# The last weight rows of a two-block transformer kernel: two of them asked for in slices of eight partitions

## The chip, the cores and the metric

The kernel runs on one core of one Trainium2 chip. A core has TensorE (PE), which multiplies matrices out of the on-chip memory of 128 partitions (SBUF) into the accumulators (PSUM); VectorE (DVE), ScalarE (ACT) and GpSimd (POOL), which work on tiles; and SyncE (SP), which here does nothing but ask for transfers. Transfers between the chip's main memory and SBUF run on 16 DMA engines of the core. The metric is device time in microseconds (us), less is better; the time of a kernel is the median of several executions. The profile is of one execution.

## The reference

Two transformer blocks over 256 tokens of width 1024, in float32. The first has dilated attention and an RWKV-7 recurrence, the second a Hyena convolution, differential attention and a mixture of 16 experts. Only the experts matter here:

```
def _expert_choice_ffn(h, w_router, w_gate, w_up, w_down):
    cap = EC_CAPACITY_FACTOR * L // N_EXPERTS            # 32 tokens for each of 16 experts
    aff = softmax(h @ w_router)
    g, idx = lax.top_k(aff.transpose(2, 0, 1), cap)
    xin = h[bi, idx]
    def expert(args):
        xe, wg, wu, wd = args
        a = xe @ wg                                      # [32, 1024] @ [1024, 2816]
        u = xe @ wu
        return (silu(a) * u) @ wd                        # [32, 2816] @ [2816, 1024]
    out = lax.map(expert, (xin, w_gate, w_up, w_down)) * g
    return zeros_like(h).at[bi, idx].add(out)
...
return _rmsnorm(x, final_norm_g)
```

The three weight matrices of an expert are 11.5 MB each; all 48 are 554 MB, and each is used once.

## The kernel before, in words

**Where weights lie.** The expert weights are one long sequence of 384 "rows", 24 for an expert: 8 of `w_gate`, 8 of `w_up`, 8 of `w_down`. A row is 2816 numbers (`FF`, 11,264 bytes) in each of the 128 partitions, 1.44 MB. SBUF holds 18 of them in a ring: row r lies in place r mod 18 (`spot`, L283). A row can be overwritten when PE has used the one 18 before it.

**How they are asked for.** `sizes` (L290 to L297) cuts the sequence into 138 transfers of up to four rows. The last eight rows, those of expert 15's `w_down`, are cut finer: seven single rows (`[FF] * 7`, rows 376 to 382) and row 383 in two pieces. SP's program (`expert_rows`, L498, called at L511 and L514) asks for them in this order. Before each it waits until the semaphore `piece_used` says that the place is free; for the rows at the end that means that PE is through the last rows of expert 14's `w_down` or the first of expert 15's `w_gate`. Each transfer counts up one of twelve semaphores `arrived` (transfer n has number n mod 12) by 16 when all of it is there.

**How they are used.** `arrive(pos)` (L1500) makes PE wait for the transfers up to a place of the sequence, in order. `product` (L1514) multiplies 32 tokens with one gate or up row (L1522). ACT and DVE work out silu(a) * u (L858, L2200 to L2208), and L1572 multiplies with the down rows as they come, 22 blocks of 1024 columns. After the last expert L1533 adds the results to their tokens, and DVE, ACT, POOL and SP normalise and store (L2223 to L2258, L518). SP has nothing else to do between the last weight row and the output.

**Other transfers named here.** ACT asks for five small loads at the very start, on a queue of its own (q10 in the profile): parts of 128, 128, 32, 32 and 24 partitions (L600 to L604). POOL loads an attention bias in pieces that go to 64 partitions each, 0 to 63 or 64 to 127:

```
pool.dma_start(bias[o:o + 64, r // 2, :, 0:T], src).then_inc(S["bias_in"], 16)          # L543
pool.dma_start(bias[o:o + 64, r // 2, :, c0:c0 + 64], src).then_inc(S["bias_in"], 16)   # L547
```

Of the kernel before, what the change touches and what calls it, by code (L numbers as in the profile page):

```python
# [11 lines left out]
P = 128  # L12
# [115 lines left out]
def program(nc, A, out):  # L128
    ctx = ExitStack()
    with ctx:  # L130
        def sem(name):
            return ctx.enter_context(nc.semaphore(name))
# [6 lines left out]
        def region(off, *shape):  # L139

            n = 1
            for s in shape:
                n *= s
            x = arena[:, off:off + n]
            if len(shape) == 2:
                x = x.rearrange("p (a b) -> p a b", a=shape[0])
            elif len(shape) == 3:
                x = x.rearrange("p (a b c) -> p a b c", a=shape[0], b=shape[1])
            elif len(shape) == 4:
                x = x.rearrange("p (a b c d) -> p a b c d", a=shape[0], b=shape[1], c=shape[2])  # L150
            return x
# [131 lines left out]
        def spot(pos):  # L283

            return home[pos % RINGF // FF] + pos % FF
# [5 lines left out]
        while sum(sizes) < (24 * E - 8) * FF:  # L291
            row = sum(sizes) // FF
            n = 1
# [3 lines left out]
        sizes += [FF] * 7 + [1792, D]  # L297
        starts = list(itertools.accumulate(sizes, initial=0))
        loads = list(zip(starts, sizes))
        NA = 12  # L300
        assert starts[-1] == E * 3 * MAT and len(first_rows) < NA
        assert all(spot(a + n - 1) == spot(a) + n - 1 and a // MAT == (a + n - 1) // MAT for a, n in loads)
        assert all(starts[n + NA] + sizes[n + NA] - RINGF >= starts[n] + sizes[n] for n in range(len(loads) - NA))
        marks = []
# [6 lines left out]
        def used_at(pos):  # L311

            return 1 + sum(m < pos for m in marks)
# [47 lines left out]
        for name in ["r_in", "n3_tr", "n3_evac", "n3_evac2", "r_mm", "r_neg", "r_exp", "aff_ready", "aff_tr", "rank_ready",  # L361
                     "rank_tr", "rs_ready", "ohot_ready", "x_gather", "xc_ready", "og_ready", "o_tr", "oc_ready", "piece_used",
                     "g_expd", "h_ready", "y3_sb", "sc_mm", "acc_done", "sq3_sum", "gain_done", "out_right", "g_scaled", "y3b_sb", "out_ready"]:
            S[name] = sem(name)
        arrived = [sem(f"load{i}_in") for i in range(NA)]
        wload = [sem(f"wload{i}") for i in range(NB)]
# [43 lines left out]
        def load(pos, n):  # L410

            e, m, c = pos // (3 * MAT), pos % (3 * MAT) // MAT, pos % MAT
            return experts[m][e * P:e * P + P, c:c + n]
# [61 lines left out]
        @block.sync  # L475
        def _(sp):
            for a in range(TT):
                sp.dma_start(xres[:, a, :], A["x"][a * P:a * P + P, :]).then_inc(S[f"xin{a}"], 16)
            for n, (name, src) in enumerate(blocks[:-1]):
                if n >= NB:  # L480
                    count, value = released[blocks[n - NB][0]]
                    sp.wait_ge(count, value)
                if name[0:2] == "up":
                    dst = wb_up[(n + 1) % NB]
                else:
                    dst = wb[(n + 1) % NB][:, :, 0:src.shape[2]]
                sp.dma_start(dst, src).then_inc(wload[(n + 1) % NB], 16)
                if n == 1:
                    sp.dma_start(lowW, A["low_up"]).then_inc(S["more_params"], 16)
                    sp.dma_start(csq[:, 256:1346], A["c_square"][:, 256:1346]).then_inc(S["more_params"], 16)  # L490

            def second_out(n, name, src):

                count, value = released[blocks[n - NB][0]]
                sp.wait_ge(count, value)
                sp.dma_start(wb[(n + 1) % NB], src).then_inc(wload[(n + 1) % NB], 16)

            def expert_rows(n):  # L498

                pos, size = loads[n]  # L500
                sp.dma_start(region(spot(pos), size), load(pos, size)).then_inc(arrived[n % NA], 16)

            first_waits = (("m_tr", 2, "z_done", 2), ("p2_ready", N2, "m_tr", 2), ("o2_mm", 8, "o2_mm", 8), ("x2_mm", 3, "x2_mm", 3),
                           ("x2_mm", 5, "x2_mm", 5), ("p2_ready", N2, "m_tr", 2), ("x2_mm", 5, "sq_sum", 15), ("m2_tr", 2, "m2_tr", 2))
            for n in first_order:
                if n == 1:
                    second_out(len(blocks) - 1, *blocks[-1])
                one, value, other, value2 = first_waits[n]
                sp.wait_ge(S[one], value)
                sp.wait_ge(S[other], value2)  # L510
                expert_rows(n)  # L511
            for n in range(len(first_rows), len(loads)):
                sp.wait_ge(S["piece_used"], used_at(loads[n][0] + loads[n][1] - RINGF))
                expert_rows(n)  # L514
            for a in (1, 0):
                sp.wait_ge(S["out_right"], 3)
                sp.wait_ge(S["out_ready"], 2 if a else 3)
                sp.dma_start(out[a * P:a * P + P, :], XG[:, a, :]).then_inc(S["store"], 16)  # L518
            sp.wait_ge(S["store"], 32)
# [357 lines left out]
        def _(pe):  # L877
# [620 lines left out]
            seen = [0]  # L1498

            def arrive(pos):  # L1500

                while starts[seen[0]] < pos:
                    pe.wait_ge(arrived[seen[0] % NA], 16 * (seen[0] // NA + 1))
                    seen[0] += 1

            def gather(e, bank, k0, k1):
# [7 lines left out]
            def product(e, i):  # L1514

                pos = e * 3 * MAT + i * FF
                arrive(pos + FF)
                k, b = i % 8, banks(e)[i // 8]
                for n in range(2):
                    for j in range(4):  # L1520
                        o = spot(pos) + j * QUARTER + n * HALFQ
                        last = mm(psum[32 * j:32 * j + CAP, b + n, 0:HALFQ], XC[:, k, :], region(o, HALFQ), start=(k == 0), stop=(k == KC - 1))  # L1522
                last.then_inc(S["piece_used"], 1)
# [24 lines left out]
            for e in range(E):  # L1548
# [18 lines left out]
                for i in range(FPP):  # L1567
                    g = i % 4
                    for n in range(2):
                        pos = e * 3 * MAT + 2 * MAT + i * D + n * 512  # L1570
                        arrive(pos + 512)
                        last = mm(psum[32 * g:32 * g + CAP, gate + 1 - n, :], HT[:, i, :], region(spot(pos), 512), start=(i < 4), stop=(i >= FPP - 4))  # L1572
                        if pos + 512 in marks:
                            last.then_inc(S["piece_used"], 1)
# [720 lines left out]
```

## Time and profile before

| what | us |
|---|---|
| median of 3 runs | 1817.69 |
| lowest, highest | 1816.87, 1818.8 |
| span of the profiled execution | 1816.2 |
| PE busy in it | 1366.6 |
| DVE busy | 437.0 |
| ACT busy | 144.2 |
| the DMA queue of SP's loads (q1), share of 16 engines | 81.5% |

The profile gives no time of its own for the profiled execution beside its span, so the median of the runs stands for it: it is 1.5 us above the span. A busy PE is not the same as a PE that bounds the kernel: matmuls are counted from start to modelled end. The chain of waits, followed back from the last instruction, says what each microsecond of the end waited for. In the page's line of 40 slices a digit is the busy share of a slice in tenths; for DMA it is the mean over the 16 engines, so that eight busy engines and eight idle ones read 5.

### The profile page before, as it was taken

The page shows a single profiled execution, that of the slowest core. Times are in us where ns is not written, and L with a number is a line of the kernel's source. Part 1 is how long each engine was busy: PE and PEld are TensorE (multiplying, and loading weights), DVE is VectorE, ACT ScalarE, POOL GpSimd, SP SyncE. Part 2 cuts the span into 40 slices and gives each one's busy share as a digit, 9 for nine tenths or more (in the row PEclk, how much of TensorE's full clock was granted, in tenths as well). Part 3 has the DMA queues.
Part 4 walks back from the last instruction along what each step waited for, and adds up shares of the span by engine and source line. Part 5 has one row for each costly group of instructions (what it writes and reads, how often), then busy time and mean ns, then how long its engine had stood idle before and what let it go on. Part 6 is the DMA issues. An engine that isn't in the chain of part 4 may idle for free.

```text
span 1816.2 us, 22417 instructions
## 1 busy us (share of the span) xinstructions
PE 1366.6 (75%) x10428; PEld 750.6 (41%) x10428; DVE 437.0 (24%) x684; ACT 144.2 (8%) x317; POOL 36.8 (2%) x54
## 2 busy tenths in 40 slices
PE   9999999999999865757666575766666575766655
PEld 7888588848765322222222131332322222322211
DVE  3553333368654101010210101020210101021012
ACT  3200022032221000000000000000000000000001
POOL 1001010000000000000000000000000000000000
PEclk9999999999999878778687787868787777778788
DMA  7425372442499999999999999999999999999995
GB/s 252 140 95 160 98 251 94 147 139 93 145 379 414 434 431 427 434 430 427 437 429 431 429 432 432 427 432 435 427 434 428 432 435 427 430 431 432 435 424 249
DMA packets 54864, 629.34 MB, mean 347 GB/s; under 512 B 3562, under 2 KB 4757, under 8 KB 37364
## 3 DMA queue, kind: packets, MB, share of 16 engines
q1 hardware_dynamic: 51952, 620.02, 81.5%
q0 software_dynamic: 2400, 7.56, 1.5%
q8 instruction: 82, 1.34, 0.3%
q10 hardware_dynamic: 420, 0.34, 0.1%
q14 instruction: 10, 0.08, 0.0%
HBM read 626.79 MB, written 1.11 MB: 346 GB/s over the span
## 4 chain that ended last, share of the span: by engine, by line
PE 55%; DMA 29%; another core or an unknown queue 12%; DVE 3%; ACT 1%; issue 1%; POOL 0%; POOLq 0%; DVEq 0%; SPq 0%; ACTq 0%
DMA arena<-in_w_up 15%; PE psum L1522 14%; PE psum L912 12%; DMA arena<-in_w_gate 11%; PE psum L1572 7%; PE psum L1282 3%; PE psum L1511 3%; DMA arena<-in_w_down 3%; PE psum L1212 2%; PE psum L915 2%; PE psum L1533 1%; PE psum L1372 1%; DVE arena L2207 1%; PE psum L918 1%; PE psum L1186 1%
## 5 line engine op out<-in xcount | busy, mean ns | idle before, releaser
L1522 PE MATMUL psum<-arena 128*32 128x352 f32 x4096 | 423.9, 577 | 329.0 <-DMA arena<-in_w_up 203.3
L1522 PEld LDWEIGHTS psum<-arena 128*32 128x32 f32 x4096 | 150.3, 133 | 602.6 <-issue 243.8
L1572 PE MATMUL psum<-arena 128*32 128x512 f32 x1408 | 238.7, 754 | 48.2 <-DMA arena<-in_w_down 48.2
L912 PE MATMUL psum<-arena 128*128 128x256 f32 x976 | 222.1, 383 | 1.3 <-ACT arena L613 0.7
L912 PEld LDWEIGHTS psum<-arena 128*128 128x128 f32 x976 | 181.9, 190 | 29.9 <-issue 2.2
L2200 DVE TENSOR_SCALAR arena<-arena 128x704 f32<-128x704 f32 x16 | 8.4, 528 | 647.5 <-ACT arena L858 647.4
L1572 PEld LDWEIGHTS psum<-arena 128*32 128x32 f32 x1408 | 66.6, 130 | 206.7 <-issue 134.0
L2207 DVE TENSOR_TENSOR arena<-psum,arena 128x704 f32<-128x704 f32 x16 | 21.5, 1344 | 319.8 <-PE psum L1522 319.8
L1511 PE MATMUL psum<-arena 128*128 128x32 f32 x512 | 86.8, 341 | 0.8 <-DVE arena L2164 0.8
L1511 PEld LDWEIGHTS psum<-arena 128*128 128x128 f32 x512 | 86.2, 266 | 2.1 <-issue 1.1
L861 ACT ACTIVATE arena<-psum 128x1024 f32<-128x1024 f32 x15 | 15.4, 1024 | 778.5 <-PE psum L1572 778.5
L2201 DVE RECIPROCAL arena<-arena 128x704 f32<-128x704 f32 x16 | 72.9, 4554 | 0.6
L1533 PE MATMUL psum<-arena 128*128 128x512 f32 x128 | 58.8, 602 | 18.2 <-ACT arena L861 18.2
L1282 PE MATMUL psum<-arena 128*128 128x256 f32 (+1 forms) x352 | 72.1, 360 | 0.0
L1282 PEld LDWEIGHTS psum<-arena 128*128 128x128 f32 x352 | 61.2, 190 | 8.6 <-issue 1.3
L1533 PEld LDWEIGHTS psum<-arena 128*128 128x128 f32 x128 | 22.8, 189 | 55.7 <-issue 55.7
L858 ACT ACTIVATE arena<-psum 128x704 f32<-128x704 f32 x16 | 12.1, 757 | 391.0 <-PE psum L1522 372.7
L1562 PE MATMUL psum<-arena 128*128 128x128 f32 x32 | 7.3, 311 | 39.9 <-DVE arena L2208 39.9
L627 ACT ACTIVATE arena<-psum 128x256 f32<-128x256 f32 (+1 forms) x43 | 17.8, 414 | 172.1 <-PE psum L912 130.8
L1212 PE MATMUL psum<-arena 128*128 128x512 f32 x64 | 28.7, 599 | 0.0
L915 PE MATMUL psum<-arena 128*64 128x512 f32 x64 | 28.6, 599 | 0.0
L916 PE MATMUL psum<-arena 128*64 128x512 f32 x64 | 28.6, 600 | 0.0
(386 smaller groups left out, 952.2 us busy)
## 6 DMA issues: line engine op xcount, KB each, us to landing
arena<-in_w_gate SPq DMA_DIRECT2D x22, 5632.0 KB, 53.7
arena<-in_w_up SPq DMA_DIRECT2D x21, 5632.0 KB, 51.7
arena<-in_w_down SPq DMA_DIRECT2D x19, 5632.0 KB, 54.9
arena<-in_w_up SPq DMA_DIRECT2D x21, 2816.0 KB, 48.5
arena<-in_w_down SPq DMA_DIRECT2D x20, 2816.0 KB, 53.8
arena<-in_w_gate SPq DMA_DIRECT2D x20, 2816.0 KB, 50.2
arena<-in_w_in SPq DMA_DIRECT2D x24, 2048.0 KB, 8.6
arena<-in_w_down SPq DMA_DIRECT2D x11, 1408.0 KB, 49.2
```

What stands on the lines that cost most here:

```text
L912: last = mm(o, block_of(blk)[:, k, c * P:c * P + P], rhs[:, k, :], start=(k == 0), stop=(k == KC - 1))
L915: mm(psum[0:64, bank_of(j), :], keys, block_of("v1")[:, k, :], start=(k == 0), stop=(k == KC - 1))
L916: last = mm(psum[64:128, bank_of(j), :], keys, block_of("v2")[:, k, :], start=(k == 0), stop=(k == KC - 1))
L918: last = mm(psum[:, bank_of(j), :], hR[:, k, c * P:c * P + P], block_of(blk)[:, k, :], start=(k == 0), stop=(k == KC - 1))
L1212: last = mm(psum[:, i, :], MG[:, k, a * P:a * P + P], block_of(name)[:, k, :], start=(k == 0), stop=(k == KC - 1))
L1282: last = mm(psum[:, bank2_of(j), t0:t1], block_of(name)[:, k, c * P:c * P + P], h2T[:, k, t0:t1], start=(k == 0), stop=(k == KC - 1))
L1511: last = mm(psum[:, bank, (k - k0) * CAP:(k - k0) * CAP + CAP], x, ohot[:, a, :], start=(a == 0), stop=(a == 1))
L1522: last = mm(psum[32 * j:32 * j + CAP, b + n, 0:HALFQ], XC[:, k, :], region(o, HALFQ), start=(k == 0), stop=(k == KC - 1))
L1533: last = mm(psum[:, 4 + 2 * a + n, :], OC[:, a, :], YS[:, 1 - n, :], start=(e == 0), stop=(e == E - 1))
L1572: last = mm(psum[32 * g:32 * g + CAP, gate + 1 - n, :], HT[:, i, :], region(spot(pos), 512), start=(i < 4), stop=(i >= FPP - 4))
L2201: link(V.reciprocal(GE, GE))
L2207: link(V.tensor_tensor(hp, split(psum[:, up:up + 2, 0:HALFQ]), split(ge), ALU.mult))
```

## The change

Transfers number 130 and 131 of the 138 (`len(loads) - 8` and `len(loads) - 7`) carry rows 377 and 378, the second and third of the single rows. Each is now asked for as sixteen transfers, of partitions 0 to 7, 8 to 15 and so on to 120 to 127, with the same bytes in the same places. Each of the sixteen counts up the same semaphore by 16, so PE waits for 256 more than before that transfer instead of 16.

```
+        NARROW = (len(loads) - 8, len(loads) - 7)
...
             def expert_rows(n):
 
                 pos, size = loads[n]
-                sp.dma_start(region(spot(pos), size), load(pos, size)).then_inc(arrived[n % NA], 16)
+                if n in NARROW:
+                    for p0 in range(0, P, 8):
+                        sp.dma_start(region(spot(pos), size)[p0:p0 + 8, :], load(pos, size)[p0:p0 + 8, :]).then_inc(arrived[n % NA], 16)
+                else:
+                    sp.dma_start(region(spot(pos), size), load(pos, size)).then_inc(arrived[n % NA], 16)
...
                 while starts[seen[0]] < pos:
-                    pe.wait_ge(arrived[seen[0] % NA], 16 * (seen[0] // NA + 1))
+                    pe.wait_ge(arrived[seen[0] % NA], 16 * (seen[0] // NA) + (256 if seen[0] in NARROW else 16))
                     seen[0] += 1
```

On SP, the end of the program before. The tile `arena` is all of SBUF that the kernel uses; behind the names stand partitions x numbers in each.

```order
L501 DMA arena<-in_w_gate 128x11264 [waits piece_used] x2
L501 DMA arena<-in_w_up 128x11264 [waits piece_used] x2
L501 DMA arena<-in_w_down 128x2816 [waits piece_used] x7
L501 DMA arena<-in_w_down 128x1792 [waits piece_used]
L501 DMA arena<-in_w_down 128x1024 [waits piece_used]
L518 DMA out<-arena 128x1024 [waits out_ready,out_right] x2
```

The same place now (L504 is the narrow form, L506 the plain one, L523 the output):

```order
L506 DMA arena<-in_w_up 128x11264 [waits piece_used] x2
L506 DMA arena<-in_w_down 128x2816 [waits piece_used]
L504 DMA arena<-in_w_down 8x2816 [waits piece_used]
L504 DMA arena<-in_w_down 8x2816 x15
L504 DMA arena<-in_w_down 8x2816 [waits piece_used]
L504 DMA arena<-in_w_down 8x2816 x15
L506 DMA arena<-in_w_down 128x2816 [waits piece_used] x4
L506 DMA arena<-in_w_down 128x1792 [waits piece_used]
L506 DMA arena<-in_w_down 128x1024 [waits piece_used]
L523 DMA out<-arena 128x1024 [waits out_ready,out_right] x2
```

Two of seven single rows became two times sixteen; only the first of each sixteen waits for `piece_used`. Nothing else moved on SP, and the other engines' instructions stand in the order they had.

## Rows read from the trace of the kernel before

**Rows 1.** The page: the span; 40 slices of it; three of the DMA queues.
```profile
span 1816.2 us, 22417 instructions
...
DMA  7425372442499999999999999999999999999995
GB/s 252 140 95 160 98 251 94 147 139 93 145 379 414 434 431 427 434 430 427 437 429 431 429 432 432 427 432 435 427 434 428 432 435 427 430 431 432 435 424 249
...
q1 hardware_dynamic: 51952, 620.02, 81.5%
...
q8 instruction: 82, 1.34, 0.3%
q10 hardware_dynamic: 420, 0.34, 0.1%
```

**Rows 2.** The chain that ended last, 1745 to 1817: start us, us, what.
```profile
1752.24 48.74 DMA arena<-in_w_down
...
1801.03 3.14 PE psum L1572 x12
1804.17 2.84 PE psum L1533 x6
```

**Rows 3.** DMA line of 1789 to 1803, 40 slices of 0.35 us: busy tenths, GB/s.
```profile
DMA  9977676635455544464554445444442211100000
GB/s 436 439 316 313 284 316 284 272 161 208 193 225 193 225 193 193 193 257 181 246 211 199 176 208 240 199 190 184 199 190 123 99 67 59 47 35 12 0 0 0
```

**Rows 4.** Stretches of the span; the last three columns are clock, DMA share, GB/s.
```profile
core 0: us, PE busy (x) PEld busy (x) DVE busy (x) ACT busy (x) POOL busy (x), PEclk, DMA share, GB/s
158.90:160.30 1.40, 1.40 (x67) 1.06 (x65) 0.00 (x0) 0.38 (x1) 0.00 (x0) 1.00 1.11 217
162.00:166.00 4.00, 4.00 (x32) 3.28 (x31) 0.42 (x1) 0.38 (x1) 2.04 (x3) 1.00 1.04 386
167.50:169.50 2.00, 2.00 (x60) 1.61 (x60) 0.36 (x1) 0.38 (x1) 0.00 (x0) 1.00 1.04 214
1300.00:1700.00 400.00, 255.92 (x1939) 104.49 (x1939) 50.65 (x57) 8.91 (x10) 0.00 (x0) 0.78 1.00 431
1733.70:1739.50 5.80, 5.77 (x40) 2.24 (x44) 0.00 (x0) 0.00 (x0) 0.00 (x0) 0.50 0.91 391
1739.50:1741.50 2.00, 2.00 (x28) 0.67 (x20) 0.00 (x0) 0.00 (x0) 0.00 (x0) 0.99 1.06 451
1792.50:1799.00 6.50, 3.33 (x22) 0.70 (x20) 0.00 (x0) 0.00 (x0) 0.00 (x0) 1.00 0.50 207
```

**Rows 5.** PE and its weight loads in order of time: start us, us, instruction, [idle before].
```profile
1785.46 5.40 PE L1572 MATMUL psum<-arena 128*32 128x512 f32 x44
1791.84 1.92 PE L1572 MATMUL psum<-arena 128*32 128x512 f32 x10 [0.98 <-DMA arena<-in_w_down]
1795.48 1.92 PE L1572 MATMUL psum<-arena 128*32 128x512 f32 x12 [1.73 <-DMA arena<-in_w_down]
1798.85 1.92 PE L1572 MATMUL psum<-arena 128*32 128x512 f32 x10 [1.44 <-DMA arena<-in_w_down]
...
1802.26 0.14 PEld L1572 LDWEIGHTS psum<-arena 128*32 128x32 f32 x2 [0.23 <-DMA arena<-in_w_down]
```

**Rows 6.** SP's transfers in order of time, and the transfers of L501 from 1724 on.
```profile
1724.25 0.80 SPq L501 DMA_DIRECT2D arena<-in_w_down  x2
...
1736.36 0.33 SPq L501 DMA_DIRECT2D arena<-in_w_down  x1
...
1749.60 2.60 SPq L501 DMA_DIRECT2D arena<-in_w_down  x1
...
1752.24 20.82 SPq L501 DMA_DIRECT2D arena<-in_w_down  x2
...
L501 SPq DMA_DIRECT2D arena<-in_w_down x9: 327/328/12720, 1724.2 to 1765.0; - x9
...
DMA to landing us min/median/max: 37.2/49.7/57.0
```

**Rows 7.** Two of the five transfers of ACT, 0 to 30 us: KB each.
```profile
arena<-in_c_bucket ACTq DMA_DIRECT2D x1, 80.0 KB
arena<-in_c_mask ACTq DMA_DIRECT2D x1, 60.0 KB
```

## The prediction

> **What bounds the kernel now.** I read the page first, then the last 70 us of the chain, then the DMA and engine rows of single stretches. The page shows a kernel of two halves: up to about 500 us the DMA line is uneven, and from the twelfth of the 40 slices on it stands at 9 with 414 to 437 GB/s until the last slice [rows 1]. In that second part weights are streamed and used once; between 1300 and 1700 us the sixteen DMA engines are 100% busy at 431 GB/s while PE is busy 256 of 400 us [rows 4]. The chain says the same of the end: 48.74 us of it are one wait on a transfer of `in_w_down`, then 3.14 us of L1572, 2.84 of L1533 up to 1807.0, and 9.2 us of normalising and storing [rows 2]. So the end is set by the last landing. The weight load of PE that waits last for a transfer starts at 1802.26 [rows 5]; I take 1802.2 for the last landing and 14.0 us behind it to the end of the span.
>
> The view that matters most is the DMA line of the last stretch [rows 3]. It holds 40 slices of 0.35 us. Up to the slices around 1791 the rate falls from 436 to some 270 GB/s, then it stays near 200 for 7 us, and from 1799 it falls to nothing at 1802. In 1792.5 to 1799 the share is 0.50 and the rate 207 GB/s, half of 431 at half the share [rows 4]. This is one half of the engines still at work at full rate each, while the other half has nothing left. Eight engines (the "early eight") finish between 1789.7 and 1792.1, eight (the "late eight") between 1799.2 and 1802.2: 10 us apart. All weights go out evenly over sixteen, so something else took time on one half. The instruction fetches of q8 are a candidate: 0.3% of 16 engines' span [rows 1] is 87 us, 10.9 on each of eight. No view says on which engines they ran.
>
> **The change part by part.** It touches only what SP asks for and what PE waits for. Rows 377 and 378 of 384 (the second and third of the last single ones) go out as sixteen transfers of 8 partitions instead of one of 128.
>
> *Instructions.* 2 issues become 32, so 30 more. One took 0.33 us [rows 6]. Two in a row took 0.80, so sixteen are 6.4 us: from 1724.65 to 1731, over before the next issue is due at 1736.36. The second row's sixteen end near 1743; the plain rows behind it now come up to 6 us later. The data of these rows land 49.7 us (median) after the issue [rows 6], so this is hidden by the queue ahead; uncovered it would be 2 x 6.4 = 12.8 us. PE's wait gets another value and costs nothing.
>
> *The length of the queue.* Issues do block when much is outstanding: the last three took 2.60 us, 12.72 (the longest) and, by the 20.82 of both, 8.1, instead of 0.33 [rows 6]. Each engine gets 8 packets and one completion for a plain row (9), but 2 for each narrow transfer if eight engines serve it, 32 a row. SP will block longer, and row 383 may be asked for as late as about 1795 instead of 1765. Behind SP there are only the later rows of the same queue, and the output. If the narrow rows' engines are the last, they have this work still before them and lose nothing. I cost it at 0; if the other eight run dry for it, they have some 15 us to spare in the forecast case.
>
> *Which engines.* An early transfer shows how few partitions are dealt out: q10 has 420 packets [rows 1]. The five loads on it (L600 to L604) have 128, 128, 32, 32 and 24 partitions; the last two are 80 and 60 KB in rows of 2.5 KB [rows 7], which is the 32 and the 24. So 344 of them are data packets and 76 completions. Four times sixteen makes 64, which leaves 12 for the 24 partitions: twelve engines, two rows each. Eight partitions thus go to eight engines, one row each, and the other eight get none of it. "DMA: Bandwidth & Descriptors" of the Trainium skill, section "Why a DMA increments its semaphore by 16 and not by 1", states the rule (the largest number up to 16 that divides the partitions) and adds that such a transfer takes the lowest-numbered engines; the trace agrees on twelve, and no row here shows the numbers.
>
> *Moved work.* Half a single row is 0.72 MB, at 207 GB/s 3.5 us, and rows at the end are 3.4 to 3.6 us apart [rows 5]; I take 3.4 us for what one row costs each engine, 0.42 for a packet. Two rows move 6.8 us from one half to the other. If the early eight take it, they end at 1792.1 + 6.8 = 1798.9 and the late ones at 1802.2 - 6.8 = 1795.4; the last landing comes 3.3 us earlier. PE could follow: from 1785.46 its L1572 work is 5.40 + 3 x 1.92 + 3.14 = 14.3 us [rows 2, 5], until 1799.8, and 2.0 us behind the landing is 1800.9.
>
> *Crowding at the destination.* This is the price that speaks against the change. Twice the trace shows sixteen engines writing into 64 partitions alone: the `bias` loads of L543 and L547. They run at 217 and 214 GB/s with the engines 100% busy, where the stretches with 128 partitions give 386 to 431 [rows 4]. So two engines that aim at neighbouring partitions each take double. A narrow transfer sends eight engines to eight neighbouring partitions, and the next one moves all of them eight on. Bounds: nothing (0), if they are far enough out of step; and, if the rate went by partitions reached, 214/8 = 27 GB/s for each transfer, 3.4 us x 32 = 108 us instead of 13.6, that is +94. They are not in step: they end within 2.4 us, five or six packets [rows 3], so it takes perhaps two of them at one place. I take the row of 214 against 431, double, for the lower 64 partitions, and treble for the upper 64 of the first row, where the other eight are still writing their own partitions until their part is done. Row 377: 8 x 0.42 x 2 = 6.8 and 8 x 0.42 x 3 = 10.2; row 378: 6.8 + 6.8. Together 30.6 instead of 13.6: +17.0.
> "SBUF — State Buffer" of the Trainium skill, section "Door 1: The DMA port swizzle", says that four neighbouring partitions, and the four 32 further on, share one of sixteen ports. By it a narrow transfer has two ports for eight engines: fully in step it would take four times as long, +40.8 us instead of +17.0, and a step that keeps its order would not loosen by itself. The halved rate in the trace agrees with it.
>
> *Sum.* Early eight: 1792.1 + 6.8 + 17.0 = 1815.9, the last landing 13.7 us later than 1802.2. Rows 379 to 383 still arrive 3.4 us apart as before, so the tail is the same. The span goes from 1816.2 to 1829.9. The runs' median (1817.69) is 1.5 above the profiled span; with it 1831.4. PE's clock: it will wait over 10 us near 1790 and may come back at half clock (1.2 GHz), as it did at 1733.7, where the granted clock is 0.50 up to 1739.5 and 0.99 (2.4 GHz) in the 2 us after [rows 4]. The burst for a row, 1.92 us at full clock, would be 3.8 for a pitch of 3.4, so PE would be busy without a break, and between 1733.7 and 1741.5 that brought the clock back. 0 to 2 us; I take 0.
>
> **The rivals.**
> 1. *The balance works*: the early eight take the two rows without crowding. For it: the 10 us gap [rows 3], and that engines 2 us apart may never meet. Against: the halved rates [rows 4]. 1817.7 - 3.3 = 1814.4.
> 2. *The late eight take them* (nothing in the trace excludes it). The end is 1802.2 + 6.8 = 1809.0 without crowding, 1824.5 in all; with pairs throughout (+13.6) 1838.1. The point from which it decides is which half these transfers run on.
> 3. *Full step*: four to one throughout, early eight: 1792.1 + 6.8 + 40.8 = 1839.7, so 1855.2. For it: each has the same order of places, so none gets out of another's way. Against: the 2.4 us between them.
> 4. *Nothing moves*: each narrow transfer is cut over all sixteen, or crowding eats just the gain (it does at an extra 3.3 us, 1.24 times the packet time). 1817.7. Against: the twelve engines of q10.
>
> **How the numbers follow.** What a measurement here can tell from no change is about 0.2%, 3.6 us. Forecast (early eight, crowded) 0.50; rival 2 0.17; rival 1 0.15; rival 4 0.12; rival 3 0.06. The forecast's own range is 1822 to 1842. The whole range is 1814 to 1846: it takes in rivals 1, 2 and 4 and leaves out rival 3 and some of the forecast's upper tail. Rival 1 lies 3.3 us below, just inside 0.2%, so it gives 0.07 to faster and 0.08 to same; rival 4 gives 0.09 to same, 0.01 to faster, 0.02 to slower. With the rest: faster 0.08, same 0.17, slower 0.75.
>
> **What would show it.** q1 has 51,952 packets; 2 x 144 become 2 x 256, so 52,176 if eight engines serve a narrow transfer (2 x 16 x 24 = 768 with sixteen). L504 has 32 issues, most at 0.3 to 0.4 us, and later ones of the queue are stretched. The DMA line after about 1768 sinks below 430 GB/s while its share stays high: packets of 11 KB that take over 0.43 us. In the forecast the half-share stretch at the end is long (10 us and more) and the last landing is near 1816. With rival 1 there is hardly a half-share stretch and the last landing is near 1799; with rival 2 uncrowded, the stretch is doubled, to some 23 us, at full rate each. I am wrong if the rate per busy engine does not fall in the narrow rows, or if the last landing is before 1805.

## The result, and the profile after

The changed kernel is slower: 1841.46 us (1839.25 to 1842.15, 4 runs) beside 1818.18 on the same chip, a ratio of 1.0127 with a 95% interval of 1.0115 to 1.0139. That is 23.3 us. The profiled execution has a span of 1839.0 us, 22.8 over the one before.

| kernel | what goes out in slices | ratio | 95% interval | span, us |
|---|---|---|---|---|
| changed | rows 377, 378: 8 neighbouring partitions | 1.0127 | 1.0115 to 1.0139 | 1839.0 |
| e1 | the same rows: every 4th, 8 partitions | 1.0101 | 1.0086 to 1.0116 | 1837.4 |
| e2 | row 377 alone: 8 neighbours | 1.0075 | 1.0060 to 1.0090 | 1828.9 |
| e3 | both: 16 neighbours | 1.0081 | 1.0064 to 1.0098 | 1831.0 |
| e4 | both: every 16th, 8 partitions | 1.0153 | 1.0138 to 1.0168 | 1843.0 |
| e5 | row 377 alone: every 4th, 4 partitions | 1.0073 | 1.0055 to 1.0091 | 1827.4 |
| e6 | both: 64 neighbours | 1.0086 | 1.0068 to 1.0104 | 1830.9 |
| e7 | both: a quarter of the columns, all partitions | 1.0001 | 0.9991 to 1.0010 | 1815.9 |
| e8 | nothing; more instructions on PE | 1.0037 | 1.0023 to 1.0051 | 1823.9 |
| e9 | a piece of row 383 alone: every 4th, 4 partitions | 1.0025 | 1.0015 to 1.0034 | 1820.9 |
| e10 | row 377 alone: 64 neighbours | 1.0052 | 1.0039 to 1.0066 | 1825.9 |

The packets came out as counted. The page's rows of the changed kernel that answer to [rows 1], with its last slices at 302 and 162 GB/s where 424 and 249 stood:

```profile
span 1839.0 us, 22447 instructions
...
GB/s 250 138 93 178 76 248 124 126 126 92 206 372 420 432 426 435 430 428 434 432 426 436 431 426 436 429 432 429 431 433 429 429 435 429 433 427 435 431 302 162
...
q1 hardware_dynamic: 52176, 620.02, 81.4%
...
q8 instruction: 82, 1.34, 0.3%
```

52,176 packets of q1 are 224 more: each narrow transfer has eight data packets and eight completions, so eight engines serve it.

PE in order of time, which answers to [rows 5]:

```profile
1789.58 3.06 PE L1577 MATMUL psum<-arena 128*32 128x512 f32 x10
1797.62 3.31 PE L1577 MATMUL psum<-arena 128*32 128x512 f32 x12 [4.98 <-DMA arena<-in_w_down]
1808.45 8.39 PE L1577 MATMUL psum<-arena 128*32 128x512 f32 x32 [7.52 <-DMA arena<-in_w_down]
1818.28 1.92 PE L1577 MATMUL psum<-arena 128*32 128x512 f32 x12 [1.44 <-DMA arena<-in_w_down]
...
1825.06 0.14 PEld L1577 LDWEIGHTS psum<-arena 128*32 128x32 f32 x2 [0.22 <-DMA arena<-in_w_down]
```

(L1577 is L1572 of before.) The waits end when a row is there: row 377 at 1797.6, row 378 at 1808.4, the last piece at 1825.0. From row 378 to the end it is 16.6 us, the five rows' usual 3.4 each. The trace of before doesn't show when its row 378 landed, since PE took four rows in one go there. An estimate is 17 us (5 x 3.4) back from 1802.2, which is 1785.2, and by it all of the loss was made before row 378 was complete: 1808.4 - 1785.2 = 23.2. From the last landing, as PE's last wait shows it, to the end of the span it is 14.0 us in both kernels. PE was at a granted clock of 0.55 to 0.72 while it waited for the two rows and at 1.00 at the end (rows below).

The DMA line of 1760 to 1840 shows where the time went. A slice is 2 us:

```profile
DMA  9999899599999899999999998553111100000290
GB/s 395 381 413 364 223 215 226 136 200 192 246 259 259 203 203 158 180 259 265 282 274 278 268 297 366 250 220 138 69 51 54 41 6 0 0 0 0 98 408 18
```

and by stretch (the columns as in [rows 4]):

```profile
1770.00:1785.00 15.00, 4.75 (x44) 1.79 (x48) 0.00 (x0) 0.00 (x0) 0.00 (x0) 0.55 0.92 214
1785.00:1797.00 12.00, 5.14 (x36) 1.17 (x28) 2.68 (x3) 0.00 (x0) 0.00 (x0) 0.72 1.01 208
1797.00:1808.00 11.00, 3.31 (x12) 0.59 (x12) 0.00 (x0) 0.00 (x0) 0.00 (x0) 0.66 0.99 281
1818.00:1823.00 5.00, 3.26 (x22) 0.82 (x22) 0.00 (x0) 0.00 (x0) 0.00 (x0) 1.00 0.12 50
```

From about 1768 to 1797 the engines are nearly as busy as ever (share 0.92 and 1.01) and move half: 214 and 208 GB/s where they moved about 430; to 1808 it is 281. Then most are done near 1816, and from there to 1824 the share is 0.12 at 50 GB/s. A sixteenth of the engines is 0.06, and one moves 26 GB/s: two engines work alone for 8 us.

The trace also holds the start, the length and the size of every single packet, and these say the same. The packets of 11,264 bytes took 0.42 us each before the change; in 1785 to 1797 of the changed kernel they took 0.79 us in the median, and hardly one less than 0.70.

SP blocked longer, as its queue rows show against [rows 6]: the 32 narrow issues take from 1724.2 to 1774.8, and the six behind them end near 1795.4. The first sixteen are through by 1729.6 and SP then waits for the place of row 378; from 1736.0 on it is blocked, for 38.7 us.

```profile
1724.20 50.64 SPq L504 DMA_DIRECT2D arena<-in_w_down  x32
1775.19 20.22 SPq L506 DMA_DIRECT2D arena<-in_w_down  x6
```

This did leave engines without work. The engines that do not serve narrow transfers have nothing to do between row 376 and row 379, and row 379 was asked for only at 1775.19:

```profile
1768.00:1776.00 8.00, 0.00 (x0) 0.00 (x0) 0.00 (x0) 0.00 (x0) 0.00 (x0) 0.61 0.85 200
```

Counted by the single packets, 14 of the 16 engines are at work from about 1769 to 1777, and all 16 shortly before and after.

### The profile page after: what moved, and what is told of

It reads as the page before. It is cut to its first block, busy times and chain, and to the rows that moved or that the text cites. A ratio compares the mean times of both kernels' runs of the same rounds, so it can differ in the third digit from the quotient of the medians.

```text
span 1839.0 us, 22447 instructions
## 1 busy us (share of the span) xinstructions
PE 1368.5 (74%) x10428; PEld 750.6 (41%) x10428; DVE 436.9 (24%) x684; ACT 144.4 (8%) x317; POOL 36.9 (2%) x54
## 3 DMA queue, kind: packets, MB, share of 16 engines
q1 hardware_dynamic: 52176, 620.02, 81.4%
## 4 chain that ended last, share of the span: by engine, by line
PE 58%; DMA 23%; another core or an unknown queue 14%; DVE 3%; ACT 1%; issue 1%; POOL 0%; POOLq 0%; DVEq 0%; SPq 0%; ACTq 0%
PE psum L1527 17%; DMA arena<-in_w_up 12%; PE psum L917 12%; DMA arena<-in_w_gate 8%; PE psum L1577 8%; PE psum L1516 4%; PE psum L1287 3%; DMA arena<-in_w_down 2%; PE psum L1538 2%; PE psum L1217 2%; PE psum L920 2%; PE psum L1377 1%; DVE arena L2212 1%; PE psum L923 1%; PE psum L1191 1%
## 5 line engine op out<-in xcount | busy, mean ns | idle before, releaser
L1577 PE MATMUL psum<-arena 128*32 128x512 f32 x1408 | 244.4, 763 | 61.8 <-DMA arena<-in_w_down 61.8
L1577 PEld LDWEIGHTS psum<-arena 128*32 128x32 f32 x1408 | 68.3, 131 | 224.6 <-issue 136.8
L1538 PEld LDWEIGHTS psum<-arena 128*128 128x128 f32 x128 | 22.8, 188 | 55.4 <-issue 55.4
```

Of the source, the lines that this page charges most:

```text
L1538: last = mm(psum[:, 4 + 2 * a + n, :], OC[:, a, :], YS[:, 1 - n, :], start=(e == 0), stop=(e == E - 1))
```

## The experiments

### Every fourth partition (e1)

```
for p0 in [32 * j + i for j in range(4) for i in range(4)]:
    ... [p0:p0 + 29:4, :]        # instead of [p0:p0 + 8, :]
```

> Rows 377 and 378 still go out as sixteen transfers of 8 partitions each, but each takes every fourth partition of a block of 32 (0, 4, ..., 28; 1, 5, ..., 29; ...) instead of 8 neighbours. Crowding at neighbouring partitions (my theory): the eight engines aim at eight different places, the extra for crowding falls from the 28 us seen for the slowest engine to at most a pair's doubling while the other eight also write there, the last landing is between 1799 and 1808 (before 1802.2, changed kernel 1825.0) and the time between 1815 and 1824. Rival A, a price per small transfer or per completion: as slow as the changed kernel, 1841. Rival B, SP's blocked queue starves the engines: also about 1841, since the number of descriptors is the same. In all cases q1 has 52,176 packets.

Measured: 1836.23 us, ratio 1.0101. Wrong for my numbers (1815 to 1824). Spreading the eight partitions gave back 1.6 us of the span and 5.2 us of the median; the profiled run was the slowest of its four. But within this run the rate answers to where the packets go. The first slices go to partitions below 64, the next to those above:

```profile
1766.00:1768.50 2.50, 2.30 (x28) 0.66 (x20) 0.00 (x0) 0.00 (x0) 0.88 (x1) 0.92 0.89 372
1770.00:1775.00 5.00, 0.00 (x0) 0.00 (x0) 0.00 (x0) 0.00 (x0) 0.00 (x0) 0.82 0.92 197
```

Transfers of the same form and size give 372 GB/s and then 197. The single packets of 11,264 bytes take 0.42 us up to 1770 and 0.85 to 0.90 us in 1771 to 1775. The other engines, still at packets of 45,056 bytes for their own partitions, are slowed with them: 1.67 us each up to 1768, 3.4 in 1770 to 1772. Spread over the lower partitions the slices are free, on the upper ones they halve the rate. And the end again has two engines alone (share 0.12, 51 GB/s in 1817.5 to 1821.5).

### One row (e2)

```
NARROW = (len(loads) - 8,)
```

> Only row 377 goes out in sixteen slices of 8 neighbouring partitions, row 378 is plain again. Crowding: half of the 28 us extra and half of the moved work, so the early eight end near 1792.1 + 3.4 + 14 = 1809.5, the time is 1817.7 + 7.3 = 1825. A price per narrow transfer that is not crowding gives the same by halves; a queue that blocks only once more than about 70 descriptors stand gives next to nothing for one row (32 descriptors fewer), so the balance alone would show: 1792.1 + 3.4 = 1795.5 against 1802.2 - 3.4 = 1798.8, a time of 1814.3.

Measured: 1831.55 us, span 12.7 over before; I had expected 1825. It is more than half of 22.8, so a queue that blocks only with both rows in it is not the cause. The end has two engines alone here too (0.12, 50 GB/s in 1810.2 to 1813.5).

### Sixteen neighbours (e3) and every sixteenth (e4)

```
e3: for p0 in range(0, P, 16): ... [p0:p0 + 16, :]
e4: for p0 in range(16): ... [p0:p0 + 113:16, :]
```

> Rows 377 and 378 go out as eight transfers of 16 neighbouring partitions each, sixteen instead of thirty-two in all; sixteen engines take one row of each, so no work moves from one half of the engines to the other. Crowding: sixteen engines aim at a quarter of the places that a plain row has, up to four at one; if they were fully in step 2 x 8 x 0.42 x 4 = 27 us instead of 6.8, and with the 10 us between the halves about twice 6.8, so the last landing is 5 to 20 us later and the time 1823 to 1838. Price per small transfer: at most half of the changed kernel's extra. No crowding: 1817.7, unchanged, as the halves keep their 10 us.

Measured: 1833.16 us, span 14.8 over before. Sixteen engines serve each transfer, so no work moves, and 14.8 us are lost nevertheless (1823 to 1838 was expected), at 229 and 211 GB/s in 1770 to 1785 and 1785 to 1797. Both halves are late, and no pair stays alone at the end. This is crowding without a shift of work.

> Rows 377 and 378 go out as sixteen transfers of 8 partitions, every sixteenth partition (0, 16, ..., 112; 1, 17, ..., 113; ...). With the map of the Trainium skill (page SBUF - State Buffer, section Door 1) these eight lie on four ports, two on each, half of them on each side. Crowding with that map: between the spread of every fourth (one on each) and the neighbours (four on each): two to one, an extra of about 13.6 for two rows, last landing about 1792.1 + 6.8 + 13.6 = 1812.5, time about 1828. A crowding that only counts neighbours would give no more than for every fourth. Price per small transfer: 1841 as in the changed kernel.

Measured: 1845.02 us, the slowest of all and 17 us over what I had expected (1828). The partitions are far apart and it is worse than with neighbours. So "neighbouring" was the wrong word for what collides. By the map of "SBUF — State Buffer" (Trainium skill, "Door 1: The DMA port swizzle") eight neighbours mean two ports for eight engines, every fourth partition eight ports, every sixteenth four. By it e1 should be faster than the changed kernel, which is measured; e4 should lie between the two, and it lies above both.

### Four engines (e5)

```
NARROW = (len(loads) - 8,)
for p0 in [16 * j + i for j in range(8) for i in range(4)]: ... [p0:p0 + 13:4, :]
```

> Only row 377, in 32 transfers of 4 partitions each (every fourth of a block of 16), which four engines serve. The runs so far leave two engines working alone at the end: the changed kernel moves about 50 GB/s in its last microseconds, twice what one engine does. Theory B: the eight engines that serve narrow transfers are six of the early eight and two of the late eight; the two late ones set the end. Each of the four gets 32 packets of 0.42 us (13.6 us) and everyone loses 3.4. If no late engine is among the four: end 1792.1 + 10.2 + crowding of 3 to 10 = 1805 to 1812, time 1821 to 1828, and the last stretch shows about 100 GB/s (four engines). If one or two are: 1802.2 + 10.2 + crowding of 3 to 10 = 1815 to 1822, time 1831 to 1838, and the last stretch shows 26 or 52 GB/s. Theory A (all eight are early ones and crowding alone did it) expects the first.

Measured: 1831.22 us, span 1827.4, last landing 1827.4 - 14.0 = 1813.4. The last stretch is at 0.23 and 95 GB/s, and that is four engines:

```profile
1766.00:1768.50 2.50, 1.04 (x16) 0.23 (x8) 0.00 (x0) 0.00 (x0) 1.13 (x1) 1.00 1.07 433
1771.00:1776.00 5.00, 0.00 (x0) 0.00 (x0) 0.00 (x0) 0.00 (x0) 0.00 (x0) 0.50 0.91 236
1809.80:1812.20 2.40, 1.96 (x12) 0.44 (x13) 0.00 (x0) 0.00 (x0) 0.00 (x0) 1.00 0.23 95
```

All four end together, so none of them is a late one. That is the first branch of what I expected, with the last landing 1.4 us beyond the 1812 it allowed and the time 3.2 us beyond its 1828. Theory A expected this branch too, so e5 by itself does not decide between the theories. What decides is that with eight engines two are left over (changed kernel, e1, e2), with four none. So I read the eight that serve 8 partitions as six early and two late. No view names an engine, but the single packets bear it out. In the changed kernel, joining each packet to the one that starts as it ends, the engines' last packets end in four groups:

| engines | last packet ends, us | read as |
|---|---|---|
| 2 | 1807.1, 1807.4 | early, not serving narrow transfers |
| 6 | 1809.5 to 1811.7 | late, not serving |
| 6 | 1814.7 to 1817.0 | early, serving |
| 2 | 1823.5, 1824.5 | late, serving |

The two engines without work from about 1769 to 1777 fit as well: by this reading only two early engines serve no narrow transfer, and the late ones still had packets of older rows to bring. In e5 four engines end by 1799.1, eight in 1807.0 to 1809.0 and four in 1812.0 to 1812.9.

### Halves (e6, e10)

```
for p0 in (0, 64): ... [p0:p0 + 64, :]        # e6: rows 377 and 378; e10: row 377
```

> Rows 377 and 378 as two transfers each, of partitions 0 to 63 and 64 to 127. All sixteen engines serve each, four packets apiece, so no work moves and there are 4 instead of 32 issues. What is left of the change is two engines aiming at one place. Crowding: the rate falls to about 215 GB/s while all are in it, so two rows take up to 13.6 us instead of 6.8: last landing 3 to 7 us later, time 1821 to 1825. If the loss was of small or many transfers: 1817.7.

Measured: 1833.22 us, span 14.7 over before, where I had expected 3 to 7. Four transfers instead of two, no work moved, and the rate is 220 and 226 GB/s at full share for 27 us:

```profile
1770.00:1785.00 15.00, 3.90 (x28) 1.38 (x32) 0.00 (x0) 0.00 (x0) 0.00 (x0) 0.50 1.00 220
1785.00:1797.00 12.00, 8.10 (x64) 2.22 (x56) 2.68 (x3) 0.00 (x0) 0.00 (x0) 0.92 1.01 226
```

> Only row 377 as two transfers of 64 partitions. The kernel with two such rows lost 14.7 us of its span. If every packet that goes to another engine's place costs both engines its time again, each half of the engines pays for its own crossing (4 of 8 packets go to the other side's places) and for the other half's, 10 us later: 3.4 + 3.4 us for one row, time 1818.1 + 7 = 1825. If only the engine that crosses paid, 3.4: 1821.5. If the loss came from how the two rows meet each other, clearly less than half of 14.7.

Measured: 1827.89 us, span 9.7 over before, more than any of the three cases had (1825 at most): one row costs 9.7, the second 5.0 more. Only the model in which both sides pay comes near the two rows together (13.6 against 14.7), but for one row it gives 6.8 and 9.7 were lost. What makes the first row dearer is open.

### Quarters of the columns (e7)

```
for q in range(4):
    sp.dma_start(region(spot(pos) + q * QUARTER, QUARTER), load(pos + q * QUARTER, QUARTER))...
```

> Rows 377 and 378 as four transfers each of all 128 partitions and a quarter of the columns (2816 bytes in each partition). Per row 36 descriptors on each engine (four times 8 packets and a completion), against 32 of the narrow form on eight engines and 9 of a plain row; no work moves and every engine keeps its own partitions. Both theories of crowding: 1817.7 to 1819, within 0.2%. Rival (the long queue blocks SP, and the engines run dry or pay per descriptor): clearly slower, over 1822, with stretched issues after these rows.

Measured: 1818.85 us beside 1818.36, a ratio of 1.0001 (0.9991 to 1.0010), though SP is blocked nearly as long as in the changed kernel (37 us from 1735.4 on):

```profile
1723.34 49.23 SPq L504 DMA_DIRECT2D arena<-in_w_down  x8
1772.62 6.91 SPq L506 DMA_DIRECT2D arena<-in_w_down  x6
```

As many descriptors on each engine (36 a row, against 32 of the narrow form), smaller packets and a blocked queue cost nothing that could be measured when each engine keeps its own partitions. The engines were not quite fed all the time either:

```profile
1767.00:1780.00 13.00, 5.56 (x40) 1.98 (x44) 0.00 (x0) 0.00 (x0) 0.00 (x0) 0.61 0.93 369
```

So e7 speaks against a price by number or size of packets. It has no engines that are left out, so the dry engines of the changed kernel are not tested by it.

### More instruction fetches (e8)

```
for h in (0, HALFQ // 2):        # on the kernel before, L1522 in two halves
    last = mm(psum[..., h:h + HALFQ // 2], XC[:, k, :], region(o + h, HALFQ // 2), ...)
```

> The kernel before, with each of L1522's matmuls of 352 columns cut into two of 176 (4096 more, and as many weight loads): 8192 instructions more on PE, which is 32 more instruction fetches of q8 on top of 82. Theory (these fetches run on the late eight and make them late): about 110 to 114 packets of q8, the distance between the halves grows from 10 us to 14 or 15 (32 x 1.07 / 8 = 4.3), the half-share stretch at the end gets longer by that much, and the time rises by about 4 us or somewhat more where PE itself gets slower. Rival (the lag has another cause): the half-share stretch stays as long as before.

Measured: 1824.30 us, ratio 1.0037 (1.0023 to 1.0051), q8 with 114 packets. The DMA line of 1789 to 1811 (slices of 0.55 us) has half its rate from about 1792 to 1806 and is empty only at 1810:

```profile
DMA  9996764463464464455445446445443100000000
GB/s 378 484 382 272 307 283 184 184 287 164 184 266 205 184 266 205 184 214 225 184 184 246 184 177 255 197 203 212 201 194 160 63 41 26 20 30 22 0 0 0
```

The early eight end where they ended, near 1792; the last packet of a weight row ends at 1809.4, before the change at 1801.8. 32 more fetches made the last landing 7.6 us later and left the early half alone. The direction is that of the theory; the size is 3.3 us over 32 x 1.07 / 8. Of that, 2.4 us are one engine alone (some 26 GB/s after 1807.0, when the other seven of the late half are done); and PE, which has 8192 more instructions, may have part in the rest.

Where the fetches run can be seen at the end. The kernel before has one at 1792.2, this one at 1798.6. Eight engines are at work at either time, the fetch's own among them; on an early engine, all of which are done by then, it would make a ninth.

### A piece for four idle engines (e9)

```
NARROW = (len(loads) - 2,)        # with the slices of e5
```

> Rows 377 and 378 are plain again. Only the piece of 1792 columns of row 383, the last but one transfer, goes out in 32 transfers of 4 partitions (every fourth of a block of 16). The four engines that serve them were early ones in the run with four: they are out of work near 1790 while the late eight still have 10 us. Each of the four gets 32 packets of 0.27 us (8.7 us, ending near 1799), the late eight lose 2.2 us. If engines alone were the limit, this is the balance without its faults: last landing 1800.0 instead of 1802.2, time 1815.9. If each engine's own places are as fast as one engine and no faster (two at one place both take double, as 197 against 372 GB/s within the run of every fourth partition says), the bytes for the late engines' places take as long whoever brings them: 1818.1, no gain, or up to 3 us slower where the four cross the late ones' writes out of step.

Measured: 1822.52 us, ratio 1.0025 (1.0015 to 1.0034); span 4.7 over before. This is the best case for the balance: the four engines have nothing else to do. They join, and the rate does not rise; at the end PE is at half clock:

```profile
1792.00:1796.00 4.00, 3.04 (x10) 0.58 (x10) 0.00 (x0) 0.00 (x0) 0.00 (x0) 0.66 0.77 207
1796.00:1800.00 4.00, 0.74 (x6) 0.17 (x8) 0.00 (x0) 0.00 (x0) 0.00 (x0) 0.91 0.77 185
1800.00:1804.00 4.00, 3.14 (x16) 0.58 (x12) 0.00 (x0) 0.00 (x0) 0.00 (x0) 0.51 0.48 167
```

Share 0.77 is twelve engines; 207 and 185 GB/s are what eight move alone (0.50 and 207 in [rows 4]). Not all of the 4.7 us is the transfers' doing. The last packet ends at 1804.7, 2.9 us after the 1801.8 of before, which is within the "up to 3 us" expected; the other 1.8 us come from PE, which was granted half its clock (0.51, 1.2 GHz) after its waits so that its work, and not a transfer, came last.

## Why the prediction was right or wrong

*What bounds, and the two halves*: right. From the end of the last weight packet, some 0.5 us before PE's last wait ends, to the end of the span it is 14.4 to 14.5 us in every kernel here but e9 (16.2, PE at half clock), and e8 shows that the fetches of PE's instructions lengthen the late half's work alone.

*Instructions and the length of the queue, 0 us*: right for the time, and the reasons mostly: SP's last issue ended near 1795, as I had said. Two engines did run dry for some 8 us in the changed kernel, and they were among the first to end (1807.1 and 1807.4), so nothing waited for them.

*Eight engines for 8 partitions*: right (52,176).

*The moved work and the crowding, 1815.9 for the early engines*: near. The early engines that serve end in 1814.7 to 1817.0. The direction, slower, rests on this step and holds: e3 and e6 lose 14.8 and 14.7 us with no work moved. A long stretch at half share, which I had named as a sign, did not come: the share falls from 0.99 to 0.12 between 1808 and 1818, because the halves no longer end apart as eight and eight.

*The step that failed: "If the early eight take it".* I had two cases, all early or all late, and took the first for the sum. The runs show a mixture, six early and two late. The early ones set 1816; the two late ones have all the late half's work and 16 packets more besides, so rival 2 holds for them: 1802.2 + 6.8 = 1809.0, and 16.0 of crowding more, 1825.0. For crowding the sum had 17.0. So the sizes of both terms were about right and the early half's end was the wrong one to add them to. That the crowding term came so near is partly luck: it was added up from doubled and trebled packets of the serving engines alone, and the runs show the packets of all engines stretched, to about double, for most of 40 us. That the time still lies inside the range I gave (to 1842) is owed to its width; the sum itself was 10 us short. The forecast for the case of the late engines, 1838.1, is 3.4 us from the 1841.5 measured.

*"Treble for the upper 64 partitions"*: the idea under it, that a packet for another engine's place costs both engines its time, is what e1 (372 against 197 GB/s), e6 and e9 show; where I put it ("neighbouring partitions") is refuted by e4. I also charged only the crossing engine. The half that is crossed loses as well (packets of 45,056 bytes at 3.4 us instead of 1.67 in e1). The crossing of the other half comes 10 us later, which is the likely reason why e6 lost 14.7 where I expected 3 to 7; e10, which should have lost 6.8 by it and lost 9.7, does not quite fit.

*Rival 1, the balance*: refuted, and not by the mixture only. e5 used four early engines alone and lost 11.2 us of the span; e9 gave idle ones the work, and the last landing came 2.9 us later, not earlier. *Rival 3* (1855.2): the time lies 14 us below it. *Rival 4* (no change) is excluded by the packet count and the time.

*Which view gave it away*: a DMA share near 1 with half the GB/s. The rate alone would not have told crowding from idleness.

What stays open: why one row in halves costs 9.7 us and the second only 5.0; why every sixteenth partition is worse than eight neighbours; and by which numbers the six and the two engines go.

## What to carry to other kernels

When half of the DMA engines end late, giving their bytes to the early half does not help as long as each engine's partitions take no more than one engine brings: look at GB/s beside the busy share, and if twelve busy engines move what eight did, the limit is likely the destination, which is the reading that fits all runs here but e4. Slice a load by columns if it must be sliced, since that left the time alone (e7); slices by partitions cost 9.7 to 26.8 us of span here for one or two rows. And weigh a shift of work against who serves it: a count of engines is not a choice of engines.

## What the runs showed of the hardware

A transfer of 64 of 128 partitions, twice, costs more than one of 128: two such rows of 1.44 MB took 14.7 us longer (e6), at full share and 220 GB/s.

PE's instruction fetches take DMA time from the weights, about 1.07 us each, and as far as e8 tells on half of the engines only: 32 more of 16 KB moved the last landing by 7.6 us and the early half's end not visibly. In this kernel the 10 us between the halves, which every run of the stream ends with, come from there as far as e8 tells.

SP's issue of a transfer can take 8 to 13 us where much is outstanding (before, e7), without measurable cost in e7. Where only some of the engines serve the transfers in front, others can run dry behind them: two did for some 8 us in the changed kernel, where it cost nothing because they ended early.
